# MoBA's first two key blocks as a fifth pair of seven block products, and the last pair's weight sums moved ahead of its neighbour's output sums

**Trace summary.** How to read it: one execution, slowest core, us unless ns; L and a number is a source line. 1 busy time by engine, 2 the same in 40 slices (tenths; PEclk the granted TensorE clock), 3 DMA queues, 4 the chain that set the end, 5 groups by cost and what they waited for, 6 DMA issues and landing times.

```text
span 937.1 us, 16357 instructions
## 1 busy us (share of the span) xinstructions
PE 929.0 (99%) x6546; PEld 868.2 (93%) x6546; DVE 820.2 (88%) x1854; ACT 279.2 (30%) x628; POOL 1.4 (0%) x8
## 2 busy tenths in 40 slices
PE   9999999999999999999999999999999999999997
PEld 8889999999999998889999999999898888898886
DVE  5779999999999988779999999998899985899963
ACT  1032122222222011263122221220424563624561
POOL 0000000000000000000000000000000000000000
PEclk9999999999999999999999999999999999999999
DMA  9952555464544750757254555546962428443101
GB/s 351 403 190 81 193 190 203 145 238 168 238 166 146 247 231 9 296 210 286 94 198 170 213 191 214 185 156 215 353 227 95 164 92 285 154 155 106 33 1 46
DMA packets 36573, 171.88 MB, mean 183 GB/s; under 512 B 5000, under 2 KB 8592, under 8 KB 23056
## 3 DMA queue, kind: packets, MB, share of 16 engines
q1 hardware_dynamic: 34976, 168.94, 49.1%
q10 hardware_dynamic: 1520, 1.89, 0.6%
HBM read 169.74 MB, written 2.64 MB: 184 GB/s over the span
## 4 chain that ended last, share of the span: by engine, by line
PE 99%; DMA 0%; DVE 0%; issue 0%; ACT 0%; DVEq 0%
PE bank L1353 29%; PE bank L1425 15%; PE bank L1073 10%; PE bank L1745 6%; PE bank L1511 5%; PE bank L1138 4%; PE bank L1731 3%; PE bank L1331 3%; PE bank L1145 3%; PE bank L1609 2%; PE bank L1628 2%; PE bank L1119 2%; PE bank L1551 1%; PE bank L1085 1%; PE bank L1677 1%; PE bank L1657 1%
## 5 line engine op out<-in xcount | busy, mean ns | idle before, releaser
L1425 PE MATMUL bank<-work,fring 128*128 128x128 f32 x1008 | 115.5, 275 | 0.0
L1425 PEld LDWEIGHTS bank<-work,fring 128*128 128x128 f32 x1008 | 114.0, 192 | 0.0
L2598 DVE SCALAR_TENSOR_TENSOR work<-work,cols 128x256 f32<-128x256 f32 x240 | 98.9, 479 | 1.0 <-ACT work L925 0.5
L1353 PE MATMUL bank<-sq,fring 128*128 128x128 f32 x640 | 84.2, 275 | 0.0
L745 ACT ACTIVATE work<-work,cols 128x256 f32<-128x256 f32 x88 | 48.0, 594 | 104.7 <-DVE work L2326 92.3
L1353 PE MATMUL bank<-ring,fring 128*128 128x128 f32 x640 | 78.0, 275 | 0.0
L1353 PE MATMUL bank<-sq,ring 128*128 128x128 f32 x640 | 78.0, 275 | 0.0
L1353 PEld LDWEIGHTS bank<-sq,fring 128*128 128x128 f32 x640 | 77.7, 192 | 0.0
L1353 PEld LDWEIGHTS bank<-ring,fring 128*128 128x128 f32 x640 | 74.7, 192 | 0.0
L1353 PEld LDWEIGHTS bank<-sq,ring 128*128 128x128 f32 x640 | 74.7, 192 | 0.0
L2339 DVE SCALAR_TENSOR_TENSOR work<-work,cols 128x256 f32<-128x256 f32 x176 | 71.5, 478 | 0.0
(11 more groups left out here) (433 smaller groups left out, 1748.0 us busy)
## 6 DMA issues: line engine op xcount, KB each, us to landing
ring<-in_ring SPq DMA_DIRECT2D x60, 1024.0 KB, 7.0
fring<-in_up SPq DMA_DIRECT2D x44, 1024.0 KB, 7.0
ada_w<-in_ada SPq DMA_DIRECT2D x48, 512.0 KB, 6.4
fring<-in_down SPq DMA_DIRECT2D x44, 512.0 KB, 4.8
ring<-in_ring SPq DMA_DIRECT2D x2, 800.0 KB, 5.7
ring<-in_first SPq DMA_DIRECT2D x3, 512.0 KB, 6.2
bias_skewed<-bias_rows SPq DMA_DIRECT2D x1, 1536.0 KB, 13.9
consts<-in_consts SPq DMA_DIRECT2D x1, 1185.5 KB, 10.0
```

The costliest lines, as they stand in the source:

```text
L1353: last = mm(bank[:, P * at:P * (at + 1)], w[:, k, P * c:P * (c + 1)], x[:, k, :], start=(k == 0), stop=(k == 3))
L1425: last = mm(bank[:, at + P * c:at + P * (c + 1)], w[:, P * c:P * (c + 1)], x, start=(i == 0 and at == 0 and c == 0), stop=(i == FF_STEPS - 1),
L2598: marks[c] = link(v.scalar_tensor_tensor(b_y[:, c, :], b_a[:, c, tap:tap + T], col("conv_w_2", 124 * l + 4 * tap + c), b_y[:, c, :], ALU.m ...
```

**Timings so far.**

- time, median of 3 runs: 938.72 us (938.55 to 938.77)
- the profiled execution, its time: 938.87 us
- its span in the profile: 937.1 us
- TensorE (PE) busy: 929.0 us, 99%
- VectorE (DVE) busy: 820.2 us, 88%
- ScalarE (ACT) busy: 279.2 us, 30%
- chain that ended last: PE 99%
- share of the chain: pairs (L1511), plain blocks (L1085): 5%, 1%

**Task.**

```python
# h: (256, 1024) after the first feed-forward
kv = rmsnorm(h, kv_norm) @ w_kv                  # w_kv: (1024, 2048)
k, v = split(kv, 2)                              # 8 heads of 128 each
k = rope(rmsnorm(k per head, k_norm))
q = rope(rmsnorm((rmsnorm(h, b_norm) @ b_w_q) per head, b_q_norm)) * 128 ** -0.5
o = softmax(mask(q @ k.T)) @ v                   # causal, one block of 256
h = h + o @ b_w_o
```

**Modification.** Blocks 16 and 17 become a first pair, so that there are five. Its second-quarter difference of activations (`a_t[0][0]`) and its first weight sums are formed while the feed-forward before still runs; its order of products is its own; the sums of squares and the turn of `rcol` move in between products. For the last pair, all weight sums stand ahead of the output sums of the pair before it, where they were interleaved.

```diff
-        A_PAIRS = ((18, 19), (20, 21), (22, 23), (24, 25))
+        A_PAIRS = ((16, 17), (18, 19), (20, 21), (22, 23), (24, 25))
...
+            pair_out(0)
             act.wait_ge(S("rcol_done"), 2)
-            rows_out(0)
-            rows_out(1)
-            pair_out(0)
             pair_scaled(0)
-            head_squares(0)
             pair_out(1)
             pair_scaled(1)
+            head_squares(0)
             pair_out(2)
             pair_scaled(2)
+            pair_out(3)
+            pair_scaled(3)
             head_squares(1)
-            pair_out(3)
+            pair_out(4)
...
-            token(16, pb[0], xg, x_ready=xg_ready(16))
-            ss(3, pb[7][:, 0:T])
-            token(17, pb[1], xg)
-            pe.wait_ge(S("rstd_done"), 4)
-            token_rstd(pb[7])
...
                     if n == 2:
                         last.then_inc(S("three_done"), 1)
+                        if i == 0:
+                            ss(3, pb[7][:, 0:T])
+                    if i == 1 and n == 6:
+                        pe.wait_ge(S("rstd_done"), 4)
+                        token_rstd(pb[7])
...
-            pair_of(0, lambda: None, None)
+            pair_of(0, lambda: None, order=(0, 3, 1, 4, 6, 2, 5))
+            pair_of(1, lambda: pe.wait_ge(S("p1_out"), 33))
             pe.wait_ge(S("xq_ready"), 8)
-            pe.wait_ge(S("p1_out"), 33)
-            pair_of(1, lambda: pe.wait_ge(S("tok_out"), 4), None)
+            pe.wait_ge(S("p1_out"), 34)
+            pair_of(2, lambda: pe.wait_ge(S("m_raw"), 9))
             pe.wait_ge(S("rcol_done"), 2)
-            pair_of(2, lambda: pe.wait_ge(S("m_raw"), 9), None)
-            pe.wait_ge(S("m_raw"), 10)
-            pair_of(3, lambda: pe.wait_ge(S("p1_out"), 35), None)
+            pair_of(3, lambda: pe.wait_ge(S("m_raw"), 10))
+            pe.wait_ge(S("m_raw"), 11)
+            pair_of(4, lambda: pe.wait_ge(S("p1_out"), 36))
...
+                    if f == 0 and i == 6:
+                        dve.wait_ge(S("xg_ready"), 20)
+                        v.tensor_tensor(a_t[0][0], xg[:, 0:4, P:T], xg[:, 0:4, 0:P], ALU.subtract)
+                if f == 0:
+                    first_terms(0, "early_sum")
                 down_out(1)
...
+            def first_terms(i, early=None):
+
+                for n in A_PAIRS[i]:
+                    arrived(dve, n)
+                if i >= 3:
+                    product(dve, A_PAIRS[i - 2][1])
+                val, gate = [slot8(n) for n in A_PAIRS[i]]
+                ins = v.tensor_tensor(a_s1[i], gate[:, 0:4], gate[:, 4:8], ALU.add)
...
+                v.tensor_tensor(gate[:, 0:4], val[:, 0:4], gate[:, 0:4], ALU.subtract)
+                return n
...
+            def rcol_out():
+
+                dve.wait_ge(S("rcol_turned"), 2)
+                v.tensor_copy(rcol[:, 0:1], pb[7][:, 0:1])
+                v.tensor_copy(rcol[:, 1:2], pb[7][:, P:P + 1]).then_inc(S("rcol_done"), 1)
+
-            residual_norm(2)
             dve.wait_ge(S("down_done"), 2 * FF_STEPS)
             dve.wait_ge(S("xg_ready"), 24)
-            x_terms(xg, a_t[0])
+            x_terms(xg, a_t[0], known=1)
+            dve.wait_ge(S("early_sum"), 1)
+            last_term(0, second_term(0))
+            residual_norm(2)
+            second = weight_terms(1)
             mean_square(3, pb[7][:, 0:T], ms[:, 0:T], D)
-            newton(3, ms[:, 0:T], rbc, nwt[:, 0:T])
-            last_term(0, weight_terms(0))
-            dve.wait_ge(S("rcol_turned"), 2)
-            v.tensor_copy(rcol[:, 0:1], pb[7][:, 0:1])
-            v.tensor_copy(rcol[:, 1:2], pb[7][:, P:P + 1]).then_inc(S("rcol_done"), 1)
+            newton(3, ms[:, 0:T], rbc, ms[:, T:2 * T])
+            last_term(1, second)
+            pair_sums(0, rcol_out)
             gained(2, a_xq, "b_norm", "xq_ready")
             dve.wait_ge(S("xq_ready"), DC)
             x_terms(a_xq, a_t[1])
-            last_term(1, weight_terms(1))
-            pair_sums(0)
             last_term(2, weight_terms(2))
+            pair_sums(1)
+            last_term(3, weight_terms(3))
             dve.wait_ge(S("gbc_in"), 32)
             for i, x in ((0, a_kt), (1, a_qt)):
                 nn = 4 + i
                 if i == 1:
-                    pair_sums(1)
-                    last_term(3, pair_sums(2, lambda: weight_terms(3)))
+                    pair_sums(2)
+                    last_term(4, weight_terms(4))
+                    pair_sums(3)
                 dve.wait_ge(S("hsq_done"), i + 1)
...
-            pair_sums(3)
+            pair_sums(4)
```

More of the change, by code:

```diff
@@ L175, in model @@
         m_y = three(W(0, 2048), DC)
-        A_PAIRS = ((18, 19), (20, 21), (22, 23), (24, 25))
-        A_BANK = ((6, 2, 3, 4), (6, 5, 0, 1), (7, 2, 3, 4), (6, 7, 0, 1))
-        A_FIRST = ((0, T), (T, 2 * T), (0, T), (0, T))
+        A_PAIRS = ((16, 17), (18, 19), (20, 21), (22, 23), (24, 25))
+        A_BANK = ((3, 0, 1, 5), (6, 2, 3, 4), (6, 5, 0, 1), (7, 2, 3, 4), (6, 7, 0, 1))
+        A_FIRST = ((0, T), (0, T), (T, 2 * T), (0, T), (0, T))
         A_TURN_BANK = (5, 2, 3, 4)
@@ L181, in model @@
         a_all = fring[:, :, :, :].rearrange("p a b c -> p (a b c)")
-        a_s1, a_s2, a_sl = [[a_all[:, 3072 * i + 1024 * j:3072 * i + 1024 * j + 1024].rearrange("p (k n) -> p k n", k=4)
-                             for i in range(2)] for j in range(3)]
+        early_sums = [three(W(9096 + 1024 * j, 10120 + 1024 * j), 4) for j in range(3)]
+        a_s1, a_s2, a_sl = [[early_sums[j]] +
+                            [a_all[:, 3072 * i + 1024 * j:3072 * i + 1024 * j + 1024].rearrange("p (k n) -> p k n", k=4)
+                             for i in (0, 1, 0, 1)] for j in range(3)]
         a_t = [[a_all[:, 6144 + 2048 * i + 512 * j:6656 + 2048 * i + 512 * j].rearrange("p (k n) -> p k n", k=4)
                 for j in range(4)] for i in range(2)]
+        a_t[0][0] = three(nwt[:, :], 4)
         M_PAIRS = ((2, 3), (4, 5), (6, 7), (8, 9), (10, 11))
@@ L242, in up_no @@
         def up_no(f, g, c):
-            return 10 + 6 * f + 2 * g + c
+            return 10 + 7 * f + 2 * g + c
         def down_place(f, group, i):
@@ L726, in out_first @@
                 at = OUT_RAW[c] + 512
-                first_out((8, 36)[f] + c, W(at, at + P), pb[OUT_PAIR_BANK[c][0]][:, 0:P])
+                first_out((8, 37)[f] + c, W(at, at + P), pb[OUT_PAIR_BANK[c][0]][:, 0:P])
             def down_first(f, group):
@@ L763, in _ @@
             root(3, 3, 3, pb[7][:, 0:T], D)
-            banks = {0: 0, 1: 1, 10: 6, 11: 7}
+            banks = {10: 6, 11: 7}
             def rows_out(s):
@@ L796, in pair_scaled @@
                 raw = a_all[:, A_RAW:A_RAW + 1024].rearrange("p (j b n) -> p j b n", j=2, b=TB)
-                dst, at = ((a_kt, 512), (a_qt, 0), (a_qt, 512), (a_v, 0))[i]
+                dst, at = ((a_kt, 0), (a_kt, 512), (a_qt, 0), (a_qt, 512), (a_v, 0))[i]
                 for b in range(TB):
@@ L854, in values_out @@
                 if n == 2:
-                    pair_scaled(3)
+                    pair_scaled(4)
                 if n in (3, 7):
@@ L1326, in out_pair @@
                             pe.wait_ge(S("t_ready"), (2, 8)[f])
-                            pe.wait_ge(S("s_ready"), (6, 22)[f])
+                            pe.wait_ge(S("s_ready"), (6, 23)[f])
                         if c == 1 and i == 5:
@@ L1368, in up_first @@
                         product_of(banks[c][0], 1, val[:, 4:8], x21, c)
-                    pe.wait_ge(S("s_ready"), 8 + 16 * f)
+                    pe.wait_ge(S("s_ready"), 8 + 17 * f)
                     product_of(banks[0][1], 2, first_last, x22, 0)
@@ L1402, in up @@
                             if c == 0 and n == (2 if first else 3):
-                                pe.wait_ge(S("s_ready"), 7 + 5 * f + g - (1 if first else 0))
+                                pe.wait_ge(S("s_ready"), 7 + 6 * f + g - (1 if first else 0))
                             if first and c == 0 and n == 3:
@@ L1482, in attention, with pair_of @@
                             .then_inc(S("o_done"), 1)
-            token(16, pb[0], xg, x_ready=xg_ready(16))
-            ss(3, pb[7][:, 0:T])
-            token(17, pb[1], xg)
-            pe.wait_ge(S("rstd_done"), 4)
-            token_rstd(pb[7])
-            def pair_of(i, waits, ready):
+            def pair_of(i, waits, order=(0, 1, 6, 2, 3, 4, 5)):
                 val, gate = [slot8(n) for n in A_PAIRS[i]]
-                x, t = (xg, a_t[0]) if i in (0, 3) else (a_xq, a_t[1])
+                x, t = (xg, a_t[0]) if i in (0, 1, 4) else (a_xq, a_t[1])
                 x11, x12, x21, x22 = x[:, 0:4, 0:P], x[:, 0:4, P:T], x[:, 4:8, 0:P], x[:, 4:8, P:T]
-                factors = ((val[:, 0:4], x11), (val[:, 4:8], x21), (a_s2[i % 2], t[1]), (a_s1[i % 2], t[0]),
-                           (gate[:, 0:4], t[2]), (a_sl[i % 2], x22), (gate[:, 4:8], t[3]))
+                factors = ((val[:, 0:4], x11), (val[:, 4:8], x21), (a_s2[i], t[1]), (a_s1[i], t[0]),
```

(68 more changed lines are left out.)

**Forecast.** TensorE was taken to bound the stage, its 1.73 us saving alone giving 937.0 us; but VectorE's +3.2 us would put its sums near 405.6 us against 403.37, +2.2 us: 940.8 us, 8 times in 10 between 938.8 and 942.0.

**After the run.** New time over old: 1.0032, so close to no change.

The changed kernel takes 941.91 us (median of 8 runs, 941.55 to 943.78), the kernel before, run beside it, 938.99 us: ratio 1.0032, 95% interval 1.0023 to 1.0041, which is 2.2 to 3.9 us more. The profiled execution took 942.27 us.

The account below looks back on a forecast made before the run.

Parts of the forecast that it names:

- forecast delay of 2.2 us: At the first attention scores: VectorE's sums done near 405.6 us against TensorE's 403.37, +2.2 us, staying through attention.
- TensorE's saving of 1.73 us: Start of the stage: pairing two plain blocks of 6.91 us each into 12.09 us removes 1.73 us of TensorE time.
- VectorE's growth of 3.2 us: VectorE's chain before the first scores: added work, less swallowed waits, plus two waits that come up, sums to +3.2 us.
- 4.4 us of work: VectorE's chain: two weight sums of 1.22 us plus output sums of 2.6, less a 0.6 us difference.
- two waits of 1.48 and 1.73 us: VectorE's existing waits in the stage, to be swallowed by the added sums, -3.2 us.
- a new one for the turned scales: VectorE waits about 0.9 us (an estimate) for scales that TensorE now turns inside the second pair.
- 1.1 us more for ScalarE's squares: VectorE's wait for the query heads' squares grows from 2.27 to about 3.4 us, without the last weight sum in it.
- two of the weight sums and one difference: Two added VectorE weight sums of 1.22 us and one 0.6 us difference fit idle time before the feed-forward's last sums.
- The slack of 0.95 us: At the first scores: TensorE passes at 403.37 us, VectorE's sums end at 402.42; forecast as hardly any slack.
- The other side: VectorE's chain grows under about 1 us, TensorE never stands and keeps 1.73 us: 937.0 us; faster by over 0.2%: 0.08.

**Why the prediction was right, and which terms were small.**

**The main cause.** The fifth pair moves work from TensorE to VectorE, whose results release TensorE at the stage's end. Counted from the stage's first product, VectorE's sums before the first scores ended 405.83 - 402.42 = 3.41 us later (405.83 is 406.33 less the 0.50 us by which this execution's stage began later), TensorE stood 2.66 us for the rotated query heads and took the first scores 2.51 us later. Behind them TensorE works without gaps, so this stays to the end (+2.9 us, interval 2.2 to 3.9). Two runs bind the loss to that chain. With ScalarE squaring half of the query heads early, which took 1.82 us off VectorE's chain up to the sums (from the stage's start 70.13 us instead of 71.95) and left TensorE's program alone, the time fell to 939.50 us, beside 939.48 of the kernel before. And the kernel before with nothing but 3.56 us of repeated reductions on VectorE's chain took 941.97 us.

**The number.** 940.8 us was forecast, with 942.0 us as the upper end; 941.91 us lies only just inside. The forecast delay of 2.2 us, added to the 938.72 us known then, gives 940.9. The rest of the distance is a kernel before that ran at 938.99 us beside the changed one, and a measured difference of 2.9 us. That the mechanism was right is shown by the terms below; that the time fell inside the range owes something to luck.

**TensorE's saving of 1.73 us was forecast right in kind, and is a bit smaller.** From the stage's first product to the first turn it took 395.85 - 334.38 = 61.47 us, where 396.69 - 333.88 = 62.81 had been: 1.34 us less. Most of the rest is one wait inside the first pair. Its fourth product has to stand for the differences of the activations: VectorE ended the last of them at 339.79 us and the product started at 339.84, so that it came 339.84 - 337.83 = 2.01 us behind the third instead of 1.73.

**VectorE's growth of 3.2 us was the decisive term, and measured 3.41.** The forecast added 4.4 us of work, took off two waits of 1.48 and 1.73 us that the work would swallow (both gone), and put in two waits: a new one for the turned scales, estimated at 0.9 us without a working (1.15), and 1.1 us more for ScalarE's squares (2.27 to 3.40 us, 1.13 more). A wait of 0.25 us that the forecast did not list was swallowed too, so that the waits shrank by 1.18 us in all and the work on the chain grew by 3.41 + 1.18 = 4.59 us, forecast 4.4. That two of the weight sums and one difference could be put in idle time ahead of the feed-forward's last sums held: those last sums still began when ScalarE released them, with 0.47 us to spare. Each weight sum of 1024 elements per partition took 1.22 us in the trace. The Trainium skill, "VectorE: DVE Perf Modes", section "The TRN2 errata — SBUF-src ops pay a fixed extra latency per instruction", gives (N + 151) / 0.96 ns for a float32 sum of N elements; worked out for 1024, that is an estimate of 1.224 us, and the trace agrees.

**The slack of 0.95 us was right.** In the kernel before, TensorE took the scores at 403.37 us where VectorE's sums had ended at 402.42. With the weight sums moved alone, VectorE's sums ended 0.64 us later and the time did not move (ratio 0.9997, 0.9988 to 1.0006). So the move is not what costs; and the fifth pair without it took 942.69 us (ratio 1.0034, 1.0021 to 1.0046), no better. The forecast counted the wider wait for the squares as a cost of 1.1 us; in the fifth pair without the move that wait was 2.27 us again, but the sums waited 1.73 us for ScalarE's copy instead, and nothing was won. That term priced one order, not the difference between the two orders.

**What was not priced: TensorE's clock.** In the profiled execution the first scores, which take 0.89 us in the kernel before, took 1.58 us at a low granted clock, 0.69 us more. With the start 0.50 us later and the scores 2.51 us later that makes 3.70 us, which is what separates the two traces at the end of attention (438.13 against 434.43 us). The clock is not the cause of the loss: with six products whose results nobody reads put where TensorE stood, the granted clock stayed at 1.00 in the trace and the kernel took 941.45 us, still 2.5 us more than the kernel before it was run beside (1.4 to 3.2).

**The other side** that the forecast named was that VectorE's chain would grow by less than about 1 us, since the extra sums would fall into waits, and TensorE's 1.73 us be kept (937.0 us). It failed on the growth: 3.46 us of waits were swallowed, but new ones of 1.15 and 1.13 us came up beside 4.59 us of work. Its condition was also wrong in itself. The slack of 0.95 us is less than the 1.73 us by which TensorE would come earlier, so by these numbers TensorE would have stood even with no growth at all; a growth of 0.95 us would have left the time as it was, and to keep all of the 1.73 us VectorE's sums would have had to end 0.78 us earlier than before.

**What to carry to other kernels.**

An engine that is 99% busy is not the only one that sets the time: ask, at each place where it takes another engine's result, how long that result had been ready, here 0.95 us. A trade of TensorE work for VectorE sums is bounded by that slack on both sides: with the feeding chain as long as before, TensorE can gain no more than the slack, and whatever VectorE's chain grows beyond it is lost, here nearly one for one (3.41 - 0.95 = 2.46 us, and the scores came 2.51 us later). Shorten the feeding chain first: halving a square and a reduction so that the first halves ran in idle time brought the time from 2.9 us above the kernel before to about level with it (0.6 us less to 1.1 us more). It did not make the pair pay: in that trace the scores, counted from the stage's start, still came 0.7 us later than before.

**What the runs showed of the hardware.**

In the profiled execution of the changed kernel, TensorE stood 2.66 us and took up work again at 403.88 us at a granted clock of 1.00. The granted clock then fell to 0.50, the lower of its two levels, 1.2 GHz, and rose again; from the mean clocks of 0.81 and 0.63 in the two stretches with a step in them, the fall is put at about 404.3 us and the rise at about 407.8 us, both estimates. The stretches (us, PE busy, granted clock, DMA share, GB/s):

```profile
401.00:403.90 2.90, 0.24 (x3) 1.00 0.00 0
403.90:404.60 0.70, 0.70 (x5) 0.81 0.00 0
404.60:405.20 0.60, 0.60 (x5) 0.50 0.00 0
...
406.40:407.20 0.80, 0.80 (x3) 0.50 0.00 0
407.20:407.95 0.75, 0.75 (x4) 0.63 0.00 0
407.95:408.60 0.65, 0.65 (x8) 1.00 0.00 0
```

Probably not every execution had it: the mean clock of the whole span, all that is known of the executions without a trace, was 0.996 in two of the eight, which took 942.27 and 943.78 us, and 0.998 or 0.999 in the six others, 941.55 to 942.01 us. With those six added products the clock did not fall in the execution profiled. With the pair alone TensorE stood longer, 3.14 us, and the clock was 1.00 from there to 410 us in the execution profiled, which took 941.85 us; but three of the four others of that kernel had mean clocks of 0.996 and 0.997 and took 942.69 to 944.09 us. In the kernel before with the repeated reductions TensorE stood 1.5 and 1.0 us around the same turns at 1.00. So what makes the clock fall here stays open. The Trainium skill, "TensorE: Matmul & The Clock Gate", section "Part 1: The HAM clock gate", says that the gate's window runs freely and that the same kernel can therefore fare differently from run to run. The spread of the clock over the eight executions is compatible with that, and no run here shows the window itself.
